# A two-layer transformer kernel on one Trainium2 core: the first loads, bias tables and unused products ahead of the first product group

## The chip, the cores and the metric

The kernel runs on one core of a Trainium2 chip. The metric is the time of one execution on the device, in microseconds (us). Three runs of the kernel before gave 3019.22, 3019.79 and 3020.56 us, median 3019.79.

The engines that matter here are PE (TensorE: matrix products and transposes; its weight loads are listed apart as PEld), DVE (VectorE), ACT (ScalarE), POOL (GpSimd) and SP (which only issues DMAs). ACT and POOL issue DMAs too.

## The reference

One token block of 256 tokens with 2048 features goes through two layers. Layer 1 is an attention mixer with a compressed branch, a selected-block branch, a window branch and a sliding-window branch, all with relative-position biases, followed by a product-key mixture of 16384 experts. Layer 2 mixes attention and a state-space scan and ends in a gated feed-forward net. The beginning is what the change touches:

```python
def hybrid_mixer(xn, w_in, ..., rel_bias, w_out):
    (q_a, kc, vc, ks, vs, kw, vw, gate_a, q_b, k_b, v_b) = jnp.split(xn @ w_in, offs, axis=-1)
    ...
    bias_a = rel_bias[:, :NSA_HEADS].reshape(REL_BUCKETS, GA, NSA_HPG).astype(f32)
    def token_bias(table, dist):
        return table[rel_bucket(dist)].transpose(2, 3, 0, 1)
    ...
    lg_c = jnp.einsum('bqghd,bcgd->bghqc', qa, kc_c, preferred_element_type=f32) * scale
    p_cmp = masked_softmax(lg_c + token_bias(bias_a, dist_c), dist_c >= 0)

h = h + hybrid_mixer(rmsnorm(h, attn_norm[l]), w_in[l], ...)
```

`xn @ w_in` is the first product: x (256 x 2048) is normed, scaled by a gain and multiplied by a matrix of 2048 rows.

## The kernel before, in words

All weights stream through SBUF in tiles of 128 x 2048 floats (1 MB), two tiles at a time (`raw[0]`, `raw[1]`). A tile is two halves of 128 x 1024. Each half is split by ACT into a rounded part `high` (`split_high`, L2235) and by DVE into the rest `low` (`split_low`, L1303); there are four buffers of each. PE then makes three products per block (high by high, high by low, low by high; `mm3`, all recorded at L647). Eight halves make a product group of `w_in_t`; halves 0 to 7 are group 0, halves 8 to 15 group 1. A wait chain ties the engines together: SP loads the next tile into a raw buffer when the second half in it has been split (`low_ready`); ACT splits half h when PE has used half h-4 (`half_used`) and its tile has landed; PE takes a half when `low_ready` says so. DVE and ACT run their instructions in program order.

The activations come from x. x is loaded in four quarters of 512 features (`load_x`, L568). PE turns each quarter by 8 transposes of 128 x 128 (`turn_x`, L1031, four for the 128 tokens i = 0 and four for i = 1, with the identity out of `turn_consts`). DVE multiplies the gain in (`x_gain`, L1519), ACT rounds (`x_high`, L2367) and DVE takes the rest (`x_low`, L1527). Quarter q serves halves 2q and 2q+1 of group 0. `x_gain(q)` takes both turns of a quarter at once.

Two products make the bias tables: `distance_table` is one product of 34 rows with 384 columns; `cmp_tables` is 15 products of a 34-row, 128-column stationary block by 16 columns (30 matrix instructions). Their inputs are three small loads (`bias_rows`, `c_onehot_rev`, `c_onehot_cmp`; 4.2, 51.0 and 70.1 KB) that POOL issues. The results go out by DVE copies L1546, L1550 and L1551. DVE, between the two splits of quarter 3 and after, and ACT, with two row squares L2260 (`square_rows`), also prepare the norm's factor.

POOL paces the loads of `cmp_w1` by PE: piece n is issued when PE has used half n-1 (L2798), and after the last piece four small loads follow (L2800, the last is `valid_c`); DVE waits for all of them before it fills `cmp_in` (L1586), and PE waits for that (`compress`).

PE's program at the start is, in order: wait for `turn_consts` (which ACT loads), turns 0 and 1, `distance_table`, turns 2 and 3, then group 0, in which turns 4 and 5 stand behind half 0, turns 6 and 7 behind half 1 and `cmp_tables` behind half 2.

Of the kernel before, what the change touches and what calls it, by code (L numbers as in the profile page):

```python
# [34 lines left out]
P = 128  # L35
T = 256
# [3 lines left out]
TILE = 2048  # L40
RAW = 2
HALF = TILE // 2
# [3 lines left out]
N = 512  # L46
# [60 lines left out]
def build(nc, ins, out):  # L107
    ctx = ExitStack()
    with ctx:
# [3 lines left out]
        def sem(name):  # L113
            return ctx.enter_context(nc.semaphore(name))
# [186 lines left out]
        gate_rows = places[:, 0:T]  # L301
        x_diagonal = places[:, N:N + T].rearrange("p (i t) -> p i t", i=TT)
        X_QUARTERS = 4
        SPREAD_BANK = 6
        dt_rows = logits2[:, 1, 0:T]

# [30 lines left out]

        x_landed = [sem(f"x_landed{q}") for q in range(X_QUARTERS)]
        turn_consts_landed = sem("turn_consts_landed")
        tables_wanted = sem("tables_wanted")  # L340
        consts_landed = sem("consts_landed")
        tables_landed = sem("tables_landed")
# [216 lines left out]
        def _(sp):  # L559
# [6 lines left out]
            def load_x(q):  # L566

                sp.dma_start(resid[:, :, N * q:N * (q + 1)], ins["x"][0].rearrange("(i p) d -> p i d", p=P)[:, :, N * q:N * (q + 1)]  # L568
                             ).then_inc(x_landed[q], 16)
# [22 lines left out]
                sp.dma_start(gates_in[:, j, :, :, :], gates_dram[:, :, bass.ds(4 * n + 2 * j, 2), :].rearrange("q p e t -> p q e t")  # L592
                             ).then_inc(mix_landed[j], 16)

            load_x(0)
            load_quad("w_in_t", 0, 0)
            load_x(1)
            load_quad("w_in_t", 0, 1)
            load_x(2)
# [43 lines left out]
        def _(pe):  # L643
# [378 lines left out]
            def turn_x(n):  # L1022

                quarter, i = n // TT, n % TT
                if i == 0:
                    pe.wait_ge(x_landed[quarter], 16)
                if n >= 4:
                    pe.wait_ge(turned_read, n - 3)
                for j in range(4):
                    c = 4 * quarter + j  # L1030
                    m = pe.transpose(bank[:, 4 + n % 4, P * j:P * j + P], resid[:, i, P * c:P * c + P], ident[:, :])  # L1031
                m.then_inc(turned, 1)
# [12 lines left out]

            def turns_and_scale(p):

                if p < 2:
                    turn_x(4 + 2 * p)
                    turn_x(5 + 2 * p)  # L1050
                elif p == 2:
                    cmp_tables()
                elif p == QUAD - 1:
                    pe.wait_ge(consts_landed, CONST_DMAS)
                    pe.wait_ge(x_scale_placed, TT)
                    pe.wait_ge(turned_read, 8)
                    for i in range(TT):
                        m = mm(bank[:, SPREAD_BANK, P * i:P * i + P], ones[:, :], x_diagonal[:, i, :])
                    m.then_inc(x_scale_spread, 1)

            pe.wait_ge(turn_consts_landed, 16)
            turn_x(0)
            turn_x(1)
            distance_table()
            turn_x(2)
            turn_x(3)
            product_group("w_in_t", 0, 0, 4, turns_and_scale,
# [209 lines left out]
        def _(dve):  # L1277
# [245 lines left out]
            def x_low(q):  # L1523
# [2 lines left out]
                dve.wait_ge(turned_high, TT * (q + 1))  # L1526
                dve.tensor_tensor(act_low[:, two, :], act_whole[:, two, :], as_f32(act_high[:, two, :]), ALU.subtract).then_inc(turned_parts, TT)  # L1527

            dve.memset(stat[:, 0:1], 0.0).then_inc(tables_wanted, 1)
            dve.memset(cbias[:, 0, :, :], NEG)  # L1530
            note(dve.memset(cbias[:, 1, :, N_CMP:], NEG))
            dve.memset(cmp_k[:, :, :], 0.0)
            dve.memset(cmp_in[:, :, :, :, :], 0.0).then_inc(cmp_dve, 1)
            dve.wait_ge(turn_consts_landed, 16)
            x_gain(0)
            split_low(half("w_in_t", 0))
            x_low(0)
            split_low(half("w_in_t", 1))
            for q in range(1, X_QUARTERS):
                x_gain(q)  # L1540
# [682 lines left out]
        @block.scalar  # L2223
        def _(act):
            prime(act, [*gates_copied, gelu_done])
            act.dma_start(turn_consts[:, :], ins["turn_consts"]).then_inc(turn_consts_landed, 16)
            act.wait_ge(tables_wanted, 1)
            act.activation(stat[:, 0:1], stat[:, 0:1], ACT.Copy)

            def split_high(h):  # L2230

                b, r, which, used = h
                act.wait_ge(raw_landed[r], 16 * used + 16)
                act.wait_ge(half_used[b], used + PRIMED)
                act.activation(high[b][:, :], raw[r][:, HALF * which:HALF * (which + 1)], ACT.Copy  # L2235
                               ).then_inc(high_ready[b], 1)
# [130 lines left out]
                act.activation(act_high[:, 4 * q:4 * q + 4, :], act_whole[:, 4 * q:4 * q + 4, :], ACT.Copy).then_inc(turned_high, TT)  # L2367

            x_squares = q1.rearrange("p c t -> p (c t)").rearrange("p (i d) -> p i d", i=TT)
            split_high(half("w_in_t", 0))  # L2370
            for q in range(X_QUARTERS):
                x_high(q)
                if q == X_QUARTERS - 1:
                    for part_ in range(X_QUARTERS):
                        act.wait_ge(x_landed[part_], 16)
                    square_rows(0, x_squares)
                if q:
                    split_high(half("w_in_t", 2 * q))
                if q == X_QUARTERS - 1:
                    square_rows(1, x_squares)  # L2380
                split_high(half("w_in_t", 2 * q + 1))
                if q == 2:
                    act.wait_ge(tables_copied, 1)
                    act.dma_start(bias_dram[:].rearrange("(h j) -> h j", j=3 * P), by_distance[0:2 * HEADS, :]).then_inc(bias_stored, 16)
# [396 lines left out]

        @block.gpsimd
        def _(pool):
            for dst, name in TABLES:
                pool.dma_start(dst, ins[name]).then_inc(tables_landed, 16)
            for q in range(X_QUARTERS):
                pool.wait_ge(x_landed[q], 16)
            for dst, name in CONSTS:
# [139 lines left out]
```

## Time and profile before

| | |
|---|---|
| median of the runs | 3019.79 us |
| profiled execution, first to last instruction (its span) | 3021.1 us |
| PE busy | 2993.0 us, 99% |
| DVE busy | 2024.4 us, 67% |
| ACT busy | 1546.4 us, 51% |
| DMA, mean | 204 GB/s |

The profiled execution has no other time than its span, which is 1.3 us above the median of the runs. PE is busy for all but 28 us of it. PE's busy time says that something was in the array, not that it ran at full speed; and a wait on another engine costs nothing as long as PE is not the one that waits.

### The profile page before, as it was taken

How to read it: one execution, taken by the hardware profiler on the slowest of the kernel's cores; microseconds unless marked ns; L12 is line 12 of the kernel's file. 1: busy time of each engine (PE TensorE's matmuls, PEld its weight loads, DVE VectorE, ACT ScalarE, POOL GpSimd, SP SyncE). 2: the span in 40 equal slices, each digit the busy share in tenths (PEclk: the TensorE clock that was granted, in tenths of full speed). 3: DMA queues.
4: the chain of work that ended last, by engine and by line, in shares of the span. 5: the costliest groups of instructions: out<-in, count | busy, mean ns of one | idle time of the engine just before them, and what ended most of it. 6: DMA issues, size and time to landing. Idle time of an engine off the chain costs nothing.

```text
span 3021.1 us, 44942 instructions
## 1 busy us (share of the span) xinstructions
PE 2993.0 (99%) x16710; PEld 2587.3 (86%) x16710; DVE 2024.4 (67%) x2723; ACT 1546.4 (51%) x2159; POOL 20.5 (1%) x42
## 2 busy tenths in 40 slices
PE   8999999999999999999999999999999999999999
PEld 8887998888888888888888888988889888888887
DVE  5776679967888865555555555776666677777443
ACT  4565434556777654444444444544555555555333
POOL 2000000000000000000000000000000000000000
PEclk9999999999999999999999999999999999999999
DMA  7444445665667767666666666434454555555555
GB/s 272 138 149 153 170 162 199 213 219 205 218 228 251 248 236 265 241 240 240 239 241 242 243 243 215 171 139 167 149 185 170 193 186 189 193 180 195 195 181 181
DMA packets 138981, 615.21 MB, mean 204 GB/s; under 512 B 12990, under 2 KB 50063, under 8 KB 73969
## 3 DMA queue, kind: packets, MB, share of 16 engines
q1 hardware_dynamic: 126976, 583.05, 54.9%
q10 hardware_dynamic: 9440, 21.93, 2.0%
q0 software_dynamic: 2464, 8.89, 0.9%
q8 instruction: 63, 1.03, 0.1%
q14 instruction: 38, 0.30, 0.0%
HBM read 578.13 MB, written 36.49 MB: 203 GB/s over the span
## 4 chain that ended last, share of the span: by engine, by line
PE 93%; DVE 2%; DMA 2%; ACT 2%; issue 1%; POOL 0%; DVEq 0%; ACTq 0%; SPq 0%; POOLq 0%
PE bank L647 92%; DVE low L1303 1%; ACT high L2235 1%; DMA raw<-in_experts_u_t 1%; PE bank L938 0%; PE bank L737 0%; DMA raw<-in_w_down_t 0%; DMA raw<-in_experts_v_t 0%; DMA big<-in_c_onehot_cmp 0%; DMA big<-in_c_valid 0%; ACT big L2293 0%; DVE resid L1888 0%; DVE big L1674 0%; PE bank L1031 0%; ACT big L2267 0%
## 5 line engine op out<-in xcount | busy, mean ns | idle before, releaser
L1303 DVE TENSOR_TENSOR low<-raw,high 128x1024 fp32r<-128x1024 f32 x1008 | 1228.4, 1222 | 858.9 <-ACT high L2235 856.9
L2235 ACT ACTIVATE high<-raw 128x1024 fp32r<-128x1024 f32 x1008 | 1058.4, 1057 | 1168.6 <-PE bank L647 797.0
L647 PE MATMUL bank<-act_both,high 128*128 128x512 f32 (+1 forms) x5088 | 1167.9, 358 | 5.4 <-DVE low L1303 3.0
L647 PEld LDWEIGHTS bank<-act_both,high 128*128 128x128 f32 x5088 | 876.4, 190 | 128.0 <-issue 12.7
L647 PE MATMUL bank<-act_both,low 128*128 128x256 f32 x4240 | 713.9, 283 | 0.0
L647 PEld LDWEIGHTS bank<-act_both,low 128*128 128x128 f32 x4240 | 626.4, 191 | 33.1
L647 PE MATMUL bank<-high,weighed_high 128*128 128x512 f32 x1024 | 398.5, 389 | 1.7 <-DVE weighed_low L1781 1.7
L647 PE MATMUL bank<-high,weighed_low 128*128 128x512 f32 x1024 | 398.4, 389 | 0.0
L647 PE MATMUL bank<-low,weighed_high 128*128 128x512 f32 x1024 | 398.3, 389 | 0.0
L647 PE MATMUL bank<-high,act_both 128*128 128x512 f32 (+1 forms) x960 | 308.7, 392 | 1.4 <-ACT big L2404 1.4
L647 PEld LDWEIGHTS bank<-high,weighed_high 128*128 128x128 f32 x1024 | 192.2, 188 | 41.7 <-issue 1.8
L647 PEld LDWEIGHTS bank<-low,weighed_high 128*128 128x128 f32 x1024 | 192.2, 188 | 39.9
L647 PEld LDWEIGHTS bank<-high,weighed_low 128*128 128x128 f32 x1024 | 192.2, 188 | 39.9
L647 PEld LDWEIGHTS bank<-high,act_both 128*128 128x128 f32 x960 | 180.1, 188 | 37.8 <-issue 1.9
L647 PE MATMUL bank<-low,act_both 128*128 128x512 f32 (+1 forms) x480 | 185.4, 386 | 0.0
L647 PE MATMUL bank<-high,ff_high 128*128 128x512 f32 x352 | 137.2, 390 | 1.7 <-DVE low L1303 1.7
L647 PE MATMUL bank<-low,ff_high 128*128 128x512 f32 x352 | 137.0, 389 | 0.0
L647 PE MATMUL bank<-high,ff_low 128*128 128x512 f32 x352 | 137.0, 389 | 0.0
L647 PEld LDWEIGHTS bank<-low,act_both 128*128 128x128 f32 x480 | 90.3, 188 | 16.9 <-issue 0.7
L647 PE MATMUL bank<-big 128*32 128x128 f32 (+10 forms) x852 | 98.5, 319 | 6.3 <-ACT big L2303 1.6
L647 PEld LDWEIGHTS bank<-big 128*128 128x128 f32 (+5 forms) x852 | 71.9, 163 | 26.5 <-issue 9.6
L2170 DVE SCALAR_TENSOR_TENSOR taps<-bank,conv,taps 128x255 f32<-128x255 f32 (+1 forms) x176 | 72.5, 474 | 25.7 <-ACT taps L2744 25.7
(285 smaller groups left out, 1934.8 us busy)
## 6 DMA issues: line engine op xcount, KB each, us to landing
raw<-in_experts_u_t SPq DMA_DIRECT2D x128, 1024.0 KB, 5.1
raw<-in_experts_v_t SPq DMA_DIRECT2D x128, 1024.0 KB, 4.8
raw<-in_w_up_t SPq DMA_DIRECT2D x88, 1024.0 KB, 4.8
raw<-in_w_in_t SPq DMA_DIRECT2D x68, 1024.0 KB, 4.8
raw<-in_w_down_t SPq DMA_DIRECT2D x44, 1024.0 KB, 4.8
raw<-in_w_out_t SPq DMA_DIRECT2D x32, 1024.0 KB, 4.8
raw<-in_peer_wq_t SPq DMA_DIRECT2D x16, 1024.0 KB, 4.8
hidden_dram<-big SPq DMA_DIRECT2D x64, 256.0 KB, 2.8
```

Source lines behind the costliest of these rows:

```text
L647: return pe.matmul(out_, lhs_t, rhs, start=start, stop=stop, skip_group_check=True)
L1303: dve.tensor_tensor(low[b][:, :], raw[r][:, HALF * which:HALF * (which + 1)], as_f32(high[b][:, :]), ALU.subtract).then_inc(low_ready[b], 1)
L2170: m = dve.scalar_tensor_tensor(taps[:, j, q, tap:T], plain, w[:, 4 * q + 2 - tap:4 * q + 3 - tap], taps[:, j, q, tap:T], ALU.mult, ALU.add)
L2235: act.activation(high[b][:, :], raw[r][:, HALF * which:HALF * (which + 1)], ACT.Copy).then_inc(high_ready[b], 1)
```

## The change: what it does

- PE begins with six products of 128 x 128 x 128 (12 matrix instructions) on a block of ones, whose result in bank 7 nothing reads. DVE fills the block first (`warm_ready`).
- The first quarter of x is loaded in two pieces, by tokens: 0 to 127 (`x_rows_landed`) and 128 to 255 (`x_landed[0]`). `turn_consts` is loaded by SP between the two (before: by ACT).
- The first weight tile is loaded as two halves, with a semaphore each.
- ACT issues the three table loads that POOL issued.
- DVE and ACT treat the first quarter of x as two blocks by tokens (`column_gain`, `column_high`, `column_low`, 128 x 512 each) instead of one of 128 x 1024. DVE now does both `low` blocks ahead of `split_low` of half 0; ACT does both `high` blocks ahead of `split_high` of half 0.
- `distance_table` stands behind turn 0, and `cmp_tables` behind turn 1, ahead of turns 2 and 3 and of all products. Turns 4 and 5 now stand behind half 1, turns 6 and 7 behind half 2.

```diff
@@ sync
-            load_x(0)
-            load_quad("w_in_t", 0, 0)
+            sp.dma_start(resid[:, 0, 0:N], ins["x"][0, 0:P, 0:N]).then_inc(x_rows_landed, 16)
+            sp.dma_start(turn_consts[:, :], ins["turn_consts"]).then_inc(turn_consts_landed, 16)
+            sp.dma_start(resid[:, 1, 0:N], ins["x"][0, P:T, 0:N]).then_inc(x_landed[0], 16)
+            sp.dma_start(raw[0][:, 0:HALF], ins["w_in_t"][0, :, 0:HALF]).then_inc(first_half_landed, 16)
+            sp.dma_start(raw[0][:, HALF:TILE], ins["w_in_t"][0, :, HALF:TILE]).then_inc(raw_landed[0], 16)
@@ tensor: turns_and_scale, called behind half p of group 0
-                if p < 2:
-                    turn_x(4 + 2 * p)
-                    turn_x(5 + 2 * p)
-                elif p == 2:
-                    cmp_tables()
+                if p in (1, 2):
+                    turn_x(2 + 2 * p)
+                    turn_x(3 + 2 * p)
...
+            pe.wait_ge(warm_ready, 1)
+            for _ in range(WARM):
+                mm(bank[:, 7, 0:P], places[:, 0:P], places[:, P:2 * P])
             pe.wait_ge(turn_consts_landed, 16)
             turn_x(0)
+            distance_table()
             turn_x(1)
-            distance_table()
+            cmp_tables()
             turn_x(2)
             turn_x(3)
@@ vector
+            dve.memset(places[:, 0:2 * P], 1.0).then_inc(warm_ready, 1)
             dve.memset(stat[:, 0:1], 0.0).then_inc(tables_wanted, 1)
...
             dve.wait_ge(turn_consts_landed, 16)
-            x_gain(0)
+            column_gain(0, act_whole, 0)
+            column_gain(0, act_whole, 1)
+            column_low(0, act_whole, 0)
+            column_low(0, act_whole, 1)
             split_low(half("w_in_t", 0))
-            x_low(0)
             split_low(half("w_in_t", 1))
@@ scalar
-            act.dma_start(turn_consts[:, :], ins["turn_consts"]).then_inc(turn_consts_landed, 16)
+            for dst, name in TABLES:
+                act.dma_start(dst, ins[name]).then_inc(tables_landed, 16)
...
-            split_high(half("w_in_t", 0))
+            column_high(0, act_whole, 0)
+            column_high(0, act_whole, 1)
+            split_high(half("w_in_t", 0), first_of_all=True)
             for q in range(X_QUARTERS):
-                x_high(q)
+                if q:
+                    x_high(q)
@@ gpsimd
-            for dst, name in TABLES:
-                pool.dma_start(dst, ins[name]).then_inc(tables_landed, 16)
```

The order on PE at the start of its program. `taps` is the block of ones, `big` holds the bias tables' inputs, `resid` is x, `act_both,high` are the products. Before:

```order
L642 UNCONDITIONAL_BRANCH
L1031 MATMUL bank<-turn_consts,resid 128x128 x8
L647 MATMUL bank<-big 32x384
L1031 MATMUL bank<-turn_consts,resid 128x128 x8
L647 MATMUL bank<-act_both,high 128x256 x2
L647 MATMUL bank<-act_both,low 128x256
```

With the change:

```order
L649 UNCONDITIONAL_BRANCH
L654 MATMUL bank<-taps 128x128 x6
L1040 MATMUL bank<-turn_consts,resid 128x128 x4
L654 MATMUL bank<-big 32x384
L1040 MATMUL bank<-turn_consts,resid 128x128 x4
L654 MATMUL bank<-big 128x16 x15
L1040 MATMUL bank<-turn_consts,resid 128x128 x8
L654 MATMUL bank<-act_both,high 128x256 x2
```

The six unused products come first, the first eight turns are parted by `distance_table`, and the 15 products of `cmp_tables` stand ahead of turns 2 and 3.

The order on DVE after its memsets, with the semaphores that each row waits for. Before:

```order
L1519 TENSOR_TENSOR act_place<-bank,turn_consts 128x2x4x128 [waits turned,turn_consts_landed]
L1303 TENSOR_TENSOR low<-raw,high 128x1024 [waits high_ready0]
L1527 TENSOR_TENSOR act_both<-act_place,act_both 128x4x256 [waits turned_high]
L1303 TENSOR_TENSOR low<-raw,high 128x1024 [waits high_ready1]
L1519 TENSOR_TENSOR act_place<-bank,turn_consts 128x2x4x128 [waits turned]
```

With the change:

```order
L1321 TENSOR_TENSOR act_place<-bank,turn_consts 128x4x128 [waits turned,turn_consts_landed]
L1321 TENSOR_TENSOR act_place<-bank,turn_consts 128x4x128 [waits turned]
L1328 TENSOR_TENSOR act_both<-act_place,act_both 128x4x128 [waits turned_high] x2
L1314 TENSOR_TENSOR low<-raw,high 128x1024 [waits high_ready0]
L1314 TENSOR_TENSOR low<-raw,high 128x1024 [waits high_ready1]
L1530 TENSOR_TENSOR act_place<-bank,turn_consts 128x2x4x128 [waits turned]
```

The first quarter's work is in four half-size instructions, and all of it now stands ahead of the two weight splits; what follows from quarter 1 on is as before.

## Rows read from the trace of the kernel before

**Rows 1.** The page: busy us of each engine and their share of the span.

```profile
PE 2993.0 (99%) x16710; PEld 2587.3 (86%) x16710; DVE 2024.4 (67%) x2723; ACT 1546.4 (51%) x2159; POOL 20.5 (1%) x42
```

**Rows 2.** Waits of PE, whole run: who waited for whom: us, times, longest.

```profile
PE bank L1031 <- DMA turn_consts<-in_turn_consts: 6.2, 1, 6.2
PE bank L647 <- DMA big<-in_c_onehot_cmp: 1.3, 1, 1.3
PE bank L647 <- DVE big L1586: 0.7, 1, 0.7
```

**Rows 3.** Chain that ended last, first 120 us: start us, us, what.

```profile
2.45 6.91 DMA big<-in_c_onehot_cmp
...
9.40 1.48 PE bank L647 x2
...
12.78 4.62 PE bank L647 x24
17.40 0.88 PE bank L1031 x8
18.27 2.88 PE bank L647 x24
...
63.27 0.28 issue
...
65.66 5.59 DMA big<-in_c_valid
...
75.40 40.40 PE bank L647 x430
```

**Rows 4.** Timeline, first 30 us: start us, us, engine, what [idle before <- releaser].

```profile
6.17 1.97 PE L1031 MATMUL bank<-turn_consts,resid 128*128 128x128 f32 x8 [6.17 <-DMA turn_consts<-in_turn_consts]
...
8.28 1.22 DVE L1519 TENSOR_TENSOR act_place<-bank,turn_consts 128x1024 f32<-128x1024 f32 x1 [3.97 <-PE bank L1031]
...
13.30 0.41 PE L647 MATMUL bank<-act_both,low 128*128 128x256 f32 x1
...
13.69 1.22 DVE L1519 TENSOR_TENSOR act_place<-bank,turn_consts 128x1024 f32<-128x1024 f32 x1
...
16.41 0.28 PE L647 MATMUL bank<-act_both,low 128*128 128x256 f32 x1
...
17.24 1.03 PE L1031 MATMUL bank<-turn_consts,resid 128*128 128x128 f32 x8
...
20.04 1.20 DVE L1519 TENSOR_TENSOR act_place<-bank,turn_consts 128x1024 f32<-128x1024 f32 x1
...
24.81 3.52 PE L647 MATMUL bank<-big 34*128 34x16 f32 x30
...
28.26 0.50 PE L647 MATMUL bank<-act_both,high 128*128 128x256 f32 x2
```

**Rows 5.** Windows: stretch, us, busy us (instructions) PE, PEld, DVE, ACT, POOL, PEclk, DMA share, GB/s.

```profile
12.60:15.80 3.20, 3.20 (x15) 3.09 (x15) 2.31 (x3) 0.80 (x1) 0.00 (x0) 1.00 0.92 289
```

**Rows 6.** DMA issues within the first us: KB, us from issue to landing.

```profile
resid<-in_x SPq DMA_DIRECT2D x1, 512.0 KB, 5.2
turn_consts<-in_turn_consts ACTq DMA_DIRECT2D x1, 120.0 KB, 5.2
```

**Rows 7.** Timelines of ACT, DVE and POOL, 36 to 66 us.

```profile
37.24 1.06 ACT L2235 ACTIVATE high<-raw 128x1024 fp32r<-128x1024 f32 x1 [0.30 <-PE bank L647]
...
49.54 1.06 ACT L2235 ACTIVATE high<-raw 128x1024 fp32r<-128x1024 f32 x1 [4.43 <-DMA raw<-in_w_in_t]
...
38.34 1.23 DVE L1303 TENSOR_TENSOR low<-raw,high 128x1024 fp32r<-128x1024 f32 x1 [0.52 <-ACT high L2235]
...
50.63 2.36 DVE L1303 TENSOR_TENSOR low<-raw,high 128x1024 fp32r<-128x1024 f32 x2 [2.08 <-ACT high L2235]
...
55.01 0.54 POOL L2798 DMA_DIRECT2D big<-in_cmp_w  x1 [2.31 <-PE bank L647]
...
63.55 0.54 POOL L2798 DMA_DIRECT2D big<-in_cmp_w  x1 [2.31 <-PE bank L647]
```

More of the change, by code:

```diff
@@ L303, in build @@
         X_QUARTERS = 4
+        WARM = 6
         SPREAD_BANK = 6
@@ L339, in build @@
         turn_consts_landed = sem("turn_consts_landed")
+        first_half_landed = sem("first_half_landed")
+        x_rows_landed = sem("x_rows_landed")
+        warm_ready = sem("warm_ready")
         tables_wanted = sem("tables_wanted")
@@ L1024, in turn_x @@
                 quarter, i = n // TT, n % TT
-                if i == 0:
+                if n == 0:
+                    pe.wait_ge(x_rows_landed, 16)
+                elif i == 0 or n == 1:
                     pe.wait_ge(x_landed[quarter], 16)
@@ L2225, in _, with split_high @@
             prime(act, [*gates_copied, gelu_done])
-            act.dma_start(turn_consts[:, :], ins["turn_consts"]).then_inc(turn_consts_landed, 16)
+            for dst, name in TABLES:
+                act.dma_start(dst, ins[name]).then_inc(tables_landed, 16)
             act.wait_ge(tables_wanted, 1)
             act.activation(stat[:, 0:1], stat[:, 0:1], ACT.Copy)
-            def split_high(h):
+            def split_high(h, first_of_all=False):
                 b, r, which, used = h
-                act.wait_ge(raw_landed[r], 16 * used + 16)
+                if first_of_all:
+                    act.wait_ge(first_half_landed, 16)
+                else:
+                    act.wait_ge(raw_landed[r], 16 * used + 16)
                 act.wait_ge(half_used[b], used + PRIMED)
```

## The prediction

> **What bounds the kernel now.** I read the page first: PE is busy 99% of the span [rows 1], so the time is PE's program plus the 28 us in which it waits. The waits say where those are: 6.2 us at the very start, for `turn_consts`, 1.3 us for the last bias table and 0.7 us for the fill of `cmp_in` belong to the stretch that the change touches [rows 2]. Nothing later is edited, and whatever follows waits for PE or for engines that PE paces, so I ask by how much the change moves PE in the first 76 us.
>
> The chain shows PE's course [rows 3]. The last table, issued by POOL at 2.45, lands at 9.36 and releases `distance_table` (1.48 us). Turns 2 and 3 follow, and half 0 begins at 12.78. Half 0 takes 4.62 us, half 1 (24 matrix instructions too) only 2.88 us. The timeline shows the same in one instruction: a product by 256 columns shows 0.41 us at 13.30 and 0.28 us at 16.41; eight turns take 1.97 us at 6.17 and 1.03 us at 17.24 [rows 4]. The column of the granted clock reads 1.00 (2.4 GHz) even in the slow stretch [rows 5], so this trace does not record that PE ran at half rate, 1.2 GHz; the durations do. Ahead of the faster rate, reached near 16 us, PE had done about 3.3 us of dense products; ahead of those, 3.4 us of one table product and eight turns had been followed by no rise [rows 3, 4]. That is all that the trace says of what brings the rate up, and the forecast hangs on it.
>
> A second chain runs close behind PE: x_gain, x_high, x_low, the splits, and the load of the next tile once a raw buffer is split. In group 0 it is limited by itself, not by PE: x_gain of quarters 1, 2 and 3 start at 13.69 and 20.04 and then as DVE comes free [rows 4]. Its nearest approach to PE is at half 12. The tile's load landed at 49.54, and the first of two splits from 50.63 ended near 51.8 (half of 2.36 us later) [rows 7]. PE started half 12 at about 54.7: POOL's piece at 55.01 was released by PE's use of half 11, and such an issue follows PE by 0.28 us [rows 3, 7]. So PE can come forward by 2.9 us before it has to wait there, as long as the second chain stays where it is.
>
> **The change part by part.** *Unused products.* DVE's fill ends near 2.1 us (a 128x256 block; estimate from its place as the first instruction), and 12 instructions at 1.97/8 = 0.25 us each, the slow rate of the turns [rows 4], take 2.95 us, so they end at 5.0. Nothing could run before the data: both the first x quarter and `turn_consts` take 5.2 us from issue [rows 6]. They cost nothing by themselves; the question is only what rate they leave.
>
> *First loads.* SP issues 256 KB of x, then `turn_consts`. One was 512 KB and landed near 5.95, the other 120 KB by ACT near 6.15 [rows 4, 6]. Bounds for turn 0 are 5.2 and 6.5 us; I take 5.9, since the first piece has half the bytes but `turn_consts` now stands behind it.
>
> *Tables by ACT.* The trace has no such load from ACT in this place. Nearest rows: `turn_consts` by ACT took 5.2 us, the table by POOL 6.9 us [rows 3, 6]. The third issue from ACT is at about 1.8 us, so bounds are 7.0 and, if it comes no sooner than before, 9.4 us. I take 8.0, between them, because they compete with x for the DMA engines.
>
> *Order on PE.* If the rate is the fast one from turn 0 on: turn 0 takes 0.44 (half of 0.88) and ends at 6.35; `distance_table` 0.74 (half of 1.48) ends at 8.74; turn 1 at 9.2; `cmp_tables`, 3.52 us where it stood at the fast rate [rows 4], at 12.7; turns 2 and 3 at 13.6. Half 0 starts at 13.6, later than before, but `cmp_tables` is done and half 0 takes 2.88 and not 4.62. Three halves and eight turns later (3 x 2.88 + 2 x 0.88 = 10.4) half 3 starts at 24.0. Before it started at 28.26 [rows 4]: a lead of 4.3 us. The split of quarter 0 is not in the way: gain, high, low of the second block behind turn 1 (0.6 us each), the split of half 0 by ACT and DVE, end near 12.8.
>
> *The second chain.* Here the lead is cut. x_gain(1) waits for turn 3 (13.7 at best) and DVE's two splits (about 13.85) and before began at 13.69: +0.15. x_gain(2) waits for turn 5, which the change puts one half later: 13.6 + 2 x 2.88 + 0.88 = 20.25, plus 0.14 of release as at 8.14 to 8.28 [rows 4]: 20.4 against 20.04, so +0.4. x_gain(3) is again DVE's own. From there on all splits, squares and tile loads of this chain are those of before, 0.4 us later, less up to 0.3 us that ACT waited for PE at 37.24 [rows 7]. So half 12 lets PE come forward by 2.9 - 0.4 = 2.5 us, not 4.3; the rest becomes waits of PE in group 1, near halves 10 to 12. Bounds of this term: tables at 7.0 leave DVE's chain in place or slightly early, 2.9 to 3.3 us; tables at 9.4 move turn 5 to 21.7 and give 1.1.
>
> *What follows.* POOL's last pieces are released by PE's use of half 14 (63.27), `valid_c` lands, DVE fills, PE goes on at 75.40 [rows 3]. All of this follows half 14 by a constant 12.1 us, so the lead is carried over, and the 0.7 us of waiting stays. POOL, freed of three issues, waits for x anyway.
>
> Sum in the likeliest case: 3021.1 - 2.5 = 3018.6 for the profiled execution, **3017.3** against the median, which lies 1.3 lower. Its own range is 3016.2 to 3018.9.
>
> **A rule beside the rows.** For `cmp_tables` at the slow rate, which rival 1 needs, the rows give 3.52 x 1.97/1.03 = 6.7 us, the ratio of eight turns at both rates [rows 4]. The Trainium skill, page "TensorE: Matmul & The Clock Gate", section LDWEIGHTS, gives a load of P columns as P/1.2 ns whatever the rows and without a slower case, about 107 ns for each of the 30 loads here, 3.2 us at either rate. By that rival 1 would shrink to some +1.2 us. The turns, each with a weight load of 128 columns, took 0.25 us at one rate and 0.13 at the other, which speaks against reading it so.
>
> **The rivals.**
> 1. *The unused products don't bring the rate up, and `cmp_tables` runs slow in front of everything* (slower). For it: 3.4 us of busy PE before 12.78 raised nothing [rows 3], and 2.95 us of products are fewer than the 3.3 us that stood before the rise. Turn 0 ends at 6.9, `distance_table` at 9.5, turn 1 at 10.5, `cmp_tables` at 17.1, turn 3 at 19.1. Half 0 takes 4.62 as before, so turn 5 ends at 19.1 + 4.62 + 2.88 + 0.88 = 27.5, x_gain(2) starts 7.5 us later than at 20.04, the second split chain is 7.5 us late at half 12 and PE 7.5 - 2.9 = 4.6 us late: **3024.4**. With `cmp_tables` at 3.52 it is +1.5, with tables at 9.4 it is +6.0. It decides as soon as x_gain(2) is more than 2.9 us late, that is turn 5 later than 22.8.
> 2. *The rate is up, but the tables land no earlier.* 125 KB took 6.9 us from POOL [rows 3], so size isn't what sets it, and from ACT they compete with SP's loads. Landing at 9.4 gives 3018.7; a landing later still, by 1 us, gives 3019.7. The Trainium skill, page "DMA: Bandwidth & Descriptors", section on why a DMA increments its semaphore by 16, has a rule for this mechanism: a DMA issued from ACT or SP is spread over the largest number up to 16 that divides the slowest dimension, which is 2 of 16 engines for 34 rows. No row here shows how many engines a load used.
> 3. *The rate rises during `cmp_tables`*: turn 3 near 16, turn 5 near 22.7, x_gain(2) 2.8 late, PE neither early nor late: **3019.7**.
> 4. *The second chain doesn't hold PE.* The tile for half 12 took about 10 us to land (its load follows the split from 38.34, and it landed at 49.54 [rows 7]), which other transfers may have stretched; if it comes sooner, PE keeps more of its 4.3 us: **3015.5**.
>
> **How the numbers follow.** Chances: forecast 0.42, rival 1 0.33, rival 2 0.10, rival 3 0.08, rival 4 0.07. The range 3015.3 to 3024.6 leaves out a little over half of rival 1's upper part and the far side of rival 4, under 0.2 together. The likeliest case and its rivals have both signs, hence its own range above. 0.2% is 6.0 us, about what a measurement of this kernel can tell from no change; no case but rival 1 with late tables reaches it, and a gain of 6 us would take more than the whole lead of 4.3 us. So: faster 0.03, same 0.89, slower 0.08.
>
> **What would show it.** In the changed profile: turn 0 starts at 5.9 and its four transposes take 0.5 us and not 1.0; `distance_table` shows 0.74 us; `cmp_tables` 3.5 us and not 6.7; the first product by 256 columns shows 0.28 us; half 0 starts near 13.6 and half 3 near 24.0; x_gain(2) starts near 20.4; PE has new waits for DVE's split of a half in group 1, about 1.8 us together; PE resumes after the fill of `cmp_in` near 72.9 and not 75.4. The prediction is wrong if the first turns are slow, if the tables land after 9.4, or if the rate, once up, falls again in the pause between the unused products and the data.

## The result, and the profile after

The changed kernel is slower: median 3023.95 us of 21 runs (3022.33 to 3029.80) against 3019.79 us of 21 runs of the kernel before (3018.28 to 3023.07). The ratio is 1.0014, with a 95% interval of 1.0008 to 1.0020 (here and below the ratios are estimated from all the runs and can differ from the quotient of two medians by 0.0002): a loss of 4.2 us, real but under the 0.2% that the chances were given for. Forecast was 3017.3, a small gain.

The waits of PE over the whole run in the profile after (us, times, longest), which answer to [rows 2]:

```profile
PE bank L654 <- DMA big<-in_c_onehot_cmp: 4.1, 1, 4.1
PE bank L654 <- DVE low L1314: 2.8, 2, 2.5
...
PE bank L654 <- DVE taps L1540: 2.1, 1, 2.1
...
PE bank L654 <- DVE big L1600: 0.5, 1, 0.5
```

The wait of 6.2 us for `turn_consts` is gone, and 2.1 us for the block of ones stand in its place; the wait for the tables has grown from 1.3 to 4.1 us. Summed, PE waits less at the start than before. The loss is in what PE calls busy. The timeline of PE, first 34 us, answers to [rows 4]:

```profile
2.12 2.93 PE L654 MATMUL bank<-taps 128*128 128x128 f32 x12 [2.12 <-DVE taps L1540]
4.98 1.12 PE L1040 MATMUL bank<-turn_consts,resid 128*128 128x128 f32 x4
10.18 1.48 PE L654 MATMUL bank<-big 34*32 34x384 f32 x2 [4.09 <-DMA big<-in_c_onehot_cmp]
11.59 1.12 PE L1040 MATMUL bank<-turn_consts,resid 128*128 128x128 f32 x4
12.64 6.58 PE L654 MATMUL bank<-big 34*128 34x16 f32 x30
19.15 1.97 PE L1040 MATMUL bank<-turn_consts,resid 128*128 128x128 f32 x8
20.77 0.78 PE L654 MATMUL bank<-act_both,high 128*128 128x256 f32 x2
...
24.33 0.28 PE L654 MATMUL bank<-act_both,low 128*128 128x256 f32 x1
...
31.80 1.04 PE L1040 MATMUL bank<-turn_consts,resid 128*128 128x128 f32 x8
32.59 0.48 PE L654 MATMUL bank<-act_both,high 128*128 128x256 f32 x2
```

Turn 0 begins 1.2 us earlier than before and runs at the slow rate all the same; so do `distance_table` (1.48 us, as before), turn 1, and `cmp_tables`, 6.58 us for the 30 instructions that took 3.52 behind half 2. Half 0 begins at 20.77 instead of 12.74, and the rate rises during it as it did before, 3.6 us after its first product (0.28 us for 256 columns at 24.33).

The chain that ended last, up to where PE goes on behind the fill of `cmp_in` (start us, us, what), answers to [rows 3]:

```profile
1.84 8.29 DMA big<-in_c_onehot_cmp
...
10.18 1.48 PE bank L654 x2
11.66 1.05 PE bank L1040 x4
12.71 6.51 PE bank L654 x30
19.22 1.90 PE bank L1040 x8
21.12 7.09 PE bank L654 x48
28.21 0.89 PE bank L1040 x8
29.19 1.24 DVE act_place L1530
...
65.54 6.63 DMA raw<-in_w_in_t
72.19 1.07 ACT high L2253
73.29 1.23 DVE low L1314
74.51 1.05 DVE big L1589 x2
75.57 0.33 DVE big L1590
75.98 0.17 DVE big L1600
...
80.05 40.04 PE bank L654 x427
```

Most of the loss on PE can be read off: half 0 starts 8.0 us late. Of that 0.8 us is the table's landing (10.13 instead of 9.36), 1.05 us turn 1, which now stands behind the table, and 6.5 us `cmp_tables`, together 8.3, less 0.3 us by which half 0 follows turn 3 more closely. In return 3.5 us of `cmp_tables` are gone from behind half 2, and the rest of the way from half 0 to half 3 is 0.2 us shorter: half 3 starts at 32.59 instead of 28.26, 4.3 us late. A wait of 0.25 us for DVE's split of a half at 41.70 comes on top. PE takes up work after the fill of `cmp_in` at 80.05 instead of 75.40, 4.65 us later, and the medians differ by 4.2.

The chain shows one thing more: behind turn 5 it does not run through PE but through the second chain, DVE, ACT and the tile loads. The fill of `cmp_in` needs two things, the load of `valid_c`, which follows PE, and DVE itself, which must first have split half 18 and done L1589 and L1590. Before, DVE came free at 68.9 and then stood idle for 2.5 us until `valid_c` landed at 71.25. In this profile the two end together: `valid_c` was issued at 70.44 and took 5.4 us, that is until 75.84, and DVE came free at 75.89. PE's side is 4.6 us later than before, DVE's 7.0 us, and the whole slack between them is used up.

The spans of the two profiles are nearly the same, 3021.3 and 3021.1 us. That is not the change: a run's time is 1.8 us more than its span (3023.07 for the profile after), so the profiled execution of before was a late one of its kind, near 3022.9 (an estimate: its span and the same 1.8 us). It had 4.7 us of waits for `low` where the one after had 2.8, and a wait of 1.7 us for `weighed_low` that the one after did not have, all behind the stretch that the change touches. The stretch itself is what has to be compared.

### The profile page after: what moved, and what is told of

It reads as the page before. It is cut to its first block, busy times and chain, and to the rows that moved or that the text cites. A ratio compares the mean times of both kernels' runs of the same rounds, so it can differ in the third digit from the quotient of the medians.

```text
span 3021.3 us, 44970 instructions
## 1 busy us (share of the span) xinstructions
PE 2998.1 (99%) x16722; PEld 2592.8 (86%) x16722; DVE 2025.6 (67%) x2726; ACT 1546.6 (51%) x2160; POOL 19.0 (1%) x39
## 4 chain that ended last, share of the span: by engine, by line
PE 94%; DVE 2%; ACT 2%; DMA 1%; issue 1%; ACTq 0%; DVEq 0%; SPq 0%
PE bank L654 93%; DVE low L1314 1%; ACT high L2253 1%; DMA raw<-in_w_in_t 1%; PE bank L945 0%; PE bank L744 0%; DMA big<-in_c_onehot_cmp 0%; ACT big L2311 0%; DVE resid L1902 0%; DVE big L1688 0%; PE bank L1040 0%; ACT big L2321 0%; PE bank L820 0%; ACT big L2278 0%; DVE big L1600 0%
```

## The experiments

Below, "resumes" is the start of PE's products behind the fill of `cmp_in` (75.40 before, 80.05 after). It sums up the first stretch in one number, free of what varies later, but it is not PE's own course alone. In four runs (without the unused products, the order alone, the tables by POOL, and the tables in 32 and 2 rows) `valid_c` landed 1.7 to 2.1 us before DVE reached the fill, so that there the second chain sets it; PE's wait for the fill is 1.3 to 1.6 us in these four, 0.7 before and 0.5 in the changed kernel. Times are medians of 11 runs each; in each batch the kernel before was run along, with medians of 3020.17, 3020.65, 3020.42 and 3020.36 us.

**The rate and the order, first batch.** The theory (A) was that the order on PE is at fault, since `cmp_tables` runs slow ahead of everything; the rival (B) was that the loads are.

`cmp_tables` back behind half 2, `distance_table` left behind turn 0:

```diff
-                if p in (1, 2):
-                    turn_x(2 + 2 * p)
-                    turn_x(3 + 2 * p)
+                if p < 2:
+                    turn_x(4 + 2 * p)
+                    turn_x(5 + 2 * p)
+                elif p == 2:
+                    cmp_tables()
...
             turn_x(1)
-            cmp_tables()
```

> The changed kernel with cmp_tables back behind half 2 and turns 4 to 7 back behind halves 0 and 1; distance_table stays behind turn 0. In the changed kernel PE resumes after the fill of cmp_in at 80.05 us, in the kernel before at 75.40. Theory A (the loss is cmp_tables at the slow rate ahead of all products, 6.6 us instead of 3.5): half 0 is then limited by the first quarter's blocks on DVE (second block behind turn 1 at 12.7) and starts near 16.3 instead of 21.1, x_gain(2) near 24 instead of 29.2, and PE resumes at 78.5 to 79. Theory B (the loss is the loads: tables, x and weights land later, and the order on PE does not matter): PE resumes at 80 as in the changed kernel. Time: A 3022.5, B 3024.

Measured: 3024.80 us, ratio 1.0013 (1.0004 to 1.0022), PE resumes at 82.38. The median is near B's 3024, the resumption is later than both forecasts. Half 0 starts at 16.07, as A said, but something new costs more than was won. PE's timeline of this run:

```profile
16.64 0.41 PE L654 MATMUL bank<-act_both,low 128*128 128x256 f32 x1
...
26.02 0.28 PE L654 MATMUL bank<-act_both,low 128*128 128x256 f32 x1
...
28.73 4.40 PE L654 MATMUL bank<-big 34*128 34x16 f32 x30
33.66 0.41 PE L654 MATMUL bank<-act_both,low 128*128 128x256 f32 x1
...
38.08 0.28 PE L654 MATMUL bank<-act_both,low 128*128 128x256 f32 x1
```

The rate had risen by half 1, fell again during the 15 small products (4.40 us instead of 3.52), and the products behind them ran slow to 38. Here the column of the granted clock records it; the windows of this run (stretch, us, busy of PE, PEld, DVE, ACT, POOL, PEclk, DMA share, GB/s):

```profile
24.00:28.00 4.00, 4.00 (x36) 4.00 (x36) 2.75 (x3) 2.96 (x3) 0.54 (x1) 1.00 0.93 346
28.00:32.00 4.00, 4.00 (x33) 3.87 (x32) 2.75 (x4) 1.49 (x2) 0.54 (x1) 0.89 0.65 218
32.00:36.00 4.00, 4.00 (x19) 3.96 (x19) 2.12 (x2) 4.00 (x4) 0.00 (x0) 0.50 0.54 225
```

0.50 is 1.2 GHz, 1.00 is 2.4 GHz, and in the last window 19 instructions ended where 35 did in the kernel before.

The whole order on PE as before, the rest changed:

```diff
             turn_x(0)
-            distance_table()
             turn_x(1)
-            cmp_tables()
+            distance_table()
```

(and the turns and `cmp_tables` in group 0 as above)

> The changed kernel with the whole order on PE as before (turns 0 and 1, distance_table, turns 2 and 3, cmp_tables behind half 2); loads, blocks and unused products stay changed. Theory A (order on PE at the slow rate): distance_table waits for its tables (10.1 us) but turn 1 does not stand behind it, DVE and ACT do the first quarter early, half 0 starts near 13.7 as against 12.78 before, and PE resumes at 76 to 76.5; time 3020.5 to 3021. Theory B (loads): little changes from the changed kernel's 80.05 and 3024.

Measured: 3022.52 us, ratio 1.0010 (1.0001 to 1.0019), PE resumes at 80.60, where A forecast 76 to 76.5. Half 0 starts at 14.3, so up to there A holds; then the rate falls in `cmp_tables` in this profile too (4.64 us) and stays down for the next half. The median lies 1.5 to 2 us above A's; how many of the runs had such a fall, one profile can't say.

Without the six unused products:

```diff
             pe.wait_ge(warm_ready, 1)
-            for _ in range(WARM):
-                mm(bank[:, 7, 0:P], places[:, 0:P], places[:, P:2 * P])
```

> The changed kernel without the six unused products. Theory A (they end at 5.0 us and leave no faster rate, since all turns and tables behind them ran slow): every later row stays where it is within 0.2 us, PE resumes at 80.0, time 3024 within 0.5. Rival: they bring the rise forward (the rise came 2.6 us after half 0 began in the changed kernel, 3.3 us after in the kernel before): half 0 takes up to 0.7 us longer and PE resumes up to 0.7 us later.

Measured: 3024.60 us, ratio 1.0015 (1.0006 to 1.0024). `cmp_tables` takes 6.58 us and half 0 starts at 20.55, as with them, and the rate rises 3.6 us after half 0's first product, as with them. So the six products do nothing in this kernel that these runs could tell. PE resumes at 80.71, 0.7 us later than in the changed kernel, with a wait for the fill of 1.4 us instead of 0.5: DVE began the fill at 76.68 and not at 75.98, since the tile for half 18 landed at 72.94 and not at 72.19.

Eight more unused products where PE waited for the tables:

```diff
             turn_x(0)
+            for _ in range(8):
+                mm(bank[:, 7, 0:P], places[:, 0:P], places[:, P:2 * P])
             distance_table()
```

> The changed kernel with eight more unused products (16 matrix instructions, 3.9 us at the slow rate) between turn 0 and distance_table, where PE waited 4.1 us for the tables. If dense products without a long pause are what was missing, the rate rises before the tables land: distance_table shows 0.74 us, cmp_tables 3.5 instead of 6.6, half 0 starts near 15.5 to 16 instead of 21.1, x_gain(2) near 22.3 and PE resumes near 75 to 75.5, time near 3019.5. If unused products of this form never raise the rate, cmp_tables stays at 6.6 and PE resumes at 80 or, since the fill ends at 10.0, at most 0.2 later; time 3024.

Measured: 3022.32 us, ratio 1.0006 (0.9997 to 1.0015), PE resumes at 79.36. PE's timeline:

```profile
5.21 0.68 PE L1040 MATMUL bank<-turn_consts,resid 128*128 128x128 f32 x4 [0.15 <-DMA turn_consts<-in_turn_consts]
5.73 1.95 PE L654 MATMUL bank<-taps 128*128 128x128 f32 x16
9.93 0.83 PE L654 MATMUL bank<-big 34*32 34x384 f32 x2 [2.25 <-DMA big<-in_c_onehot_cmp]
10.69 0.66 PE L1040 MATMUL bank<-turn_consts,resid 128*128 128x128 f32 x4
11.28 5.82 PE L654 MATMUL bank<-big 34*128 34x16 f32 x30
17.03 1.97 PE L1040 MATMUL bank<-turn_consts,resid 128*128 128x128 f32 x8
```

In this execution the rate was up from turn 0 on (0.68 us for four transposes instead of 1.12), held over a pause of 2.25 us, and was lost inside `cmp_tables`, which still took 5.82 us. The granted clock stood at 1.00 until 12.0 and at 0.50 from 12.25 on, about 0.8 us into `cmp_tables`. So the rate that my forecast asked for from turn 0 on can be had, and `cmp_tables` runs slow all the same. Whether its small products let the rate fall here, or the pause that had ended 2.2 us earlier, this run does not separate. The tables landed at 9.9, not at the 8.0 of the forecast.

**The parts alone, second batch.** The order alone, in the kernel before:

```diff
-                if p < 2:
-                    turn_x(4 + 2 * p)
-                    turn_x(5 + 2 * p)
-                elif p == 2:
-                    cmp_tables()
+                if p in (1, 2):
+                    turn_x(2 + 2 * p)
+                    turn_x(3 + 2 * p)
...
             turn_x(0)
-            turn_x(1)
             distance_table()
+            turn_x(1)
+            cmp_tables()
```

> The kernel before with only PE's order changed (distance_table behind turn 0, cmp_tables behind turn 1, turns 4 to 7 one half later). Tables land at 9.4 as before. At the slow rate: distance_table ends at 10.9, turn 1 at 11.9, cmp_tables at 18.5, turns 2 and 3 at 20.4; half 0 starts near 20.5 and is slow until the rate rises; PE resumes near 79 to 79.5. Theory A (the order is the main cause): 3023 to 3023.5, most of the loss of 4.2 us. If loads and tables were the main cause, PE resumes near 76 and the time is at most 3021.5.

Measured: 3023.65 us, ratio 1.0009 (1.0000 to 1.0018), PE resumes at 79.87. PE's timeline has the same rows as the changed kernel's, 0.8 us earlier:

```profile
9.39 1.48 PE L647 MATMUL bank<-big 34*32 34x384 f32 x2 [2.19 <-DMA big<-in_c_onehot_cmp]
10.81 1.11 PE L1031 MATMUL bank<-turn_consts,resid 128*128 128x128 f32 x4
11.85 6.58 PE L647 MATMUL bank<-big 34*128 34x16 f32 x30
```

The order by itself gives most of the loss: 3.0 us by the medians of this batch, and by the resume 4.5 us, of which 0.9 is a longer wait for the fill (1.6 instead of 0.7). That wait is the second chain's: `valid_c` landed near 74.2, but DVE, late by the split of half 18, began the fill at 75.84. The run moves `distance_table`, `cmp_tables` and turns 4 to 7 together and does not say what each of them costs.

What is left without order and tables:

```diff
@@ scalar
-            for dst, name in TABLES:
-                act.dma_start(dst, ins[name]).then_inc(tables_landed, 16)
@@ gpsimd
+            for dst, name in TABLES:
+                pool.dma_start(dst, ins[name]).then_inc(tables_landed, 16)
```

(in the changed kernel, with PE's whole order as before)

> The changed kernel with PE's order as before and tables by POOL: what is left of the change is the x and weight loads in pieces, turn_consts by SP, the first quarter in blocks, and the unused products. If the loss is order plus tables, this equals the kernel before within 1 us: 3019.5 to 3021, half 0 starts at 12.5 to 13.5. If the pieces and blocks cost something by themselves (two half-size instructions instead of one on DVE and ACT, both ahead of the weight split), half 0 starts after 13.5 and the time is above 3021.

Measured: 3020.67 us against 3020.65, ratio 1.0000 (0.9991 to 1.0009), half 0 at 13.31. The pieces, the blocks and the unused products together cost and bring nothing that shows (the interval leaves room for 2.7 us either way). Turn 0 began at 4.85, but turns 2 and 3 waited 1.3 us for the second quarter of x. This profile resumes late, at 78.17, because the rate fell behind `cmp_tables` once more:

```profile
25.18 3.52 PE L654 MATMUL bank<-big 34*128 34x16 f32 x30
...
29.68 0.28 PE L654 MATMUL bank<-act_both,low 128*128 128x256 f32 x1
30.03 0.41 PE L654 MATMUL bank<-act_both,low 128*128 128x256 f32 x1
```

Between this run and the one with PE's order restored only the issuer of the tables differs. With the tables from ACT the median was 2.3 us above its batch's, with the tables from POOL 0.0, and half 0 started at 14.31 against 13.31. So with PE's order as before, issuing the three loads from ACT costs something; 1.0 us of it shows ahead of half 0, the rest is not explained. With the changed order, the tables from POOL (the next run) and from ACT (the changed kernel) are 3.1 and 4.2 us above their batches, a difference within the noise.

The tables by POOL, all else changed (the loop with the three loads moved back from ACT to POOL):

> The changed kernel with the three tables issued by POOL again. In the changed kernel the last table took 8.3 us from ACT and landed at 10.1, and the third and fourth quarter of x and the first two weight tiles landed about 2.2 us later than before (POOL's wait for x ended at 18.39 instead of 16.22). Theory C (34 rows issued from ACT are served by few of the 16 DMA engines, which delays whatever queues behind them there): POOL's wait for x ends at 16 to 16.5, the table lands near 9.3, PE runs 0.8 us earlier, turns 0.7 us earlier than that where they waited for x. Rival: the delay of x comes from the smaller pieces (five issues instead of two ahead of the second quarter): x stays at 18.4. PE resumes after the fill of cmp_in near 79 (C) or 80 (rival), 3023 or 3024.

Measured: 3023.77 us, ratio 1.0011 (1.0002 to 1.0020), PE resumes at 81.17. C falls in this form: the wait for x still ends late (18.28), and the tables landed at 10.4, no earlier than from ACT. The later x belongs to the loads in pieces.

The tables by ACT in 32 and 2 rows:

```diff
-            for dst, name in TABLES:
-                act.dma_start(dst, ins[name]).then_inc(tables_landed, 16)
+            for piece in (slice(0, BUCKETS), slice(BUCKETS, BUCKETS + 2)):
+                for dst, name in TABLES:
+                    act.dma_start(dst[piece], ins[name][piece]).then_inc(tables_landed, 16)
```

(and PE waits for the count of six loads instead of three)

> The changed kernel with each table loaded by ACT in two pieces, rows 0 to 31 and rows 32 and 33 (six issues). Theory C (34 rows are spread over 2 engines, 32 rows over 16): the last table lands near 7 to 7.5 instead of 10.1, POOL's wait for x ends near 16.3, distance_table starts near 7.5, cmp_tables ends near 16 instead of 19.2, half 0 starts near 18, PE resumes near 77 to 77.5, time near 3021.5. Rival (tables from ACT are late because they share the engines with SP's loads, whatever their rows): they land at 10 or later, since six issues take longer than three, and nothing is gained: 3024.

Measured: 3022.32 us, ratio 1.0007 (0.9998 to 1.0016), PE resumes at 78.52. `distance_table` starts at 8.61, with six issues instead of three, where it started at 9.70 to 10.39 in the six profiles with 34 rows from ACT; POOL's wait for x ends at 17.20. The median is 1.7 us above its batch's, against 4.2 for the changed kernel. So the split of the rows does matter: by 1.1 to 1.8 us where the table is used, less than C's figure and more than the rival's.

**Can the fall be avoided, third batch.** `cmp_tables` spread, two of its products behind each block of halves 0 to 3, in the kernel before:

```diff
-                elif p == 2:
-                    cmp_tables()
...
-            def cmp_tables():
-                for c in range(N_CMP):
+            def cmp_tables(k):
+                if 2 * k >= N_CMP:
+                    return
+                for c in range(2 * k, min(2 * k + 2, N_CMP)):
...
+            product(b, [...], (act_high, act_low), 4, turns_and_scale, ..., after=cmp_tables)
```

> The kernel before with the 15 products of cmp_tables spread over group 0, two behind each block of weights of halves 0 to 3, instead of 15 in a row behind half 2. In three of four profiles with the 15 in a row behind half 2 PE fell to half rate at their end and the next half took 2 to 3 us longer; in the profile of before it did not. Theory D (15 tiny products in a row let the rate fall, in a good part of the executions): the profile shows no fall, PE resumes near 75.4 to 75.9, and the median is 1 to 1.5 us below that of before with a narrower spread: near 3019.0, highest under 3022. Rival (the falls come at random, or the price is in the products themselves): median and spread as before, 3020.2.

Measured: 3020.83 us against 3020.42, ratio 1.0002 (0.9993 to 1.0011). No fall in its profile, but each pair of products stands at 0.61 us, and PE resumes at 76.94, not 75.4 to 75.9. By the rows, the eight groups take 4.7 us together where the 15 in a row took 3.52. The range of the 11 runs is 3.9 us, that of the 27 runs of before 5.3. D's gain did not come.

The same spread in the changed kernel, `distance_table` left behind turn 0:

> The changed kernel with cmp_tables spread over halves 0 to 3 and turns 4 to 7 back behind halves 0 and 1; distance_table stays behind turn 0, tables by ACT, unused products kept. It differs from the run with cmp_tables back behind half 2 (PE resumed at 82.4, 3024.8) by the spread alone. Theory D: no fall of the rate after half 2, half 0 starts near 16.3, PE resumes near 78.5 to 79, median 3021.5 to 3022. Rival (the fall in that run had another cause): 82 and 3024.8 again.

Measured: 3025.01 us, ratio 1.0015 (1.0006 to 1.0024), PE resumes at 84.34. D is wrong here outright: with small products mixed into halves 0 to 2 the rate did not rise until 29.07, 13.1 us after the first product of half 0; in the other thirteen profiles it took 1.6 to 5.0 us, and in the two others with the spread it had come before the first pair.

The spread with PE's order as before, tables in 32 and 2 rows by ACT, no unused products:

> The changed kernel with PE's order as before except that cmp_tables is spread over halves 0 to 3, with tables by ACT in 32 and 2 rows, and without the unused products: the best of the loads and of the order. Turn 0 starts near 5.0, distance_table near 8.0 to 8.6, turn 2 waits for the second quarter of x until 11.5 to 12, half 0 starts near 13.5, PE resumes near 76. If the early turn_consts and tables are worth something it is at or below the kernel with the spread alone, 3018.5 to 3019; if the later second quarter (12.6 instead of 10.5) decides, it is 0.5 to 1 us above it.

Measured: 3022.12 us, ratio 1.0008 (0.9999 to 1.0017). PE resumes at 76.32, as forecast, yet the median is 1.3 us above the spread alone. Its runs reach from 3019.32 to 3027.19; one profile can't say which of them had a slower start. That stays open.

**Dense unused products alone, last run**, in the kernel before:

```diff
+            pe.wait_ge(warm_ready, 1)
+            for _ in range(8):
+                mm(bank[:, 7, 0:P], places[:, 0:P], places[:, P:2 * P])
             pe.wait_ge(turn_consts_landed, 16)
             turn_x(0)
             turn_x(1)
+            for _ in range(3):
+                mm(bank[:, 7, 0:P], places[:, 0:P], places[:, P:2 * P])
             distance_table()
```

(DVE fills the block of ones first, as in the changed kernel.)

> The kernel before with unused products added alone: eight (16 matrix instructions) from the start, where PE waits for turn_consts until 6.1, and three between turn 1 and distance_table, where it waited 1.3 us for the tables. Nothing else is changed. In eight profiles with six products ahead of turn 0 the turn behind them was fast in two (0.66 us instead of 1.1), and in both the rate fell again before half 0. Theory A': more of them, with shorter pauses, keep the rate up more often, but turns and small products in between let it fall: half 0 begins at 12.7 as before, and is fast in this profile or not; the median is 0 to 1.5 us below that of before. Rival (unused products are worth nothing or delay turn 0 and the tables when they run slow): 3020.4 to 3021, half 0 slow from 12.7 to 13.3 on.

Measured: 3019.43 us against 3020.36, ratio 0.9997 (0.9988 to 1.0006): not told apart from no change. PE's timeline:

```profile
2.13 3.57 PE L648 MATMUL bank<-taps 128*128 128x128 f32 x16 [2.13 <-DVE taps L1535]
...
9.37 0.83 PE L648 MATMUL bank<-big 34*32 34x384 f32 x2 [1.50 <-DMA big<-in_c_onehot_cmp]
10.41 1.09 PE L1032 MATMUL bank<-turn_consts,resid 128*128 128x128 f32 x8 [0.21 <-DMA resid<-in_x]
12.70 0.77 PE L648 MATMUL bank<-act_both,high 128*128 128x256 f32 x2 [1.20 <-DVE act_both L1533]
```

The rate was up for the table and for turns 0 to 3; then PE waited 1.2 us for DVE and began half 0 slow again. Behind `cmp_tables` the rate fell once more (a product of 256 columns showed 0.41 us at 29.44), and PE resumed at 76.17, 0.8 us later than before.

## Why the prediction was wrong

- **"If the rate is the fast one from turn 0 on."** This is the step that failed, and with it the likeliest case. In the changed kernel turn 0 took 1.12 us and `cmp_tables` 6.58. In the eight profiles with six unused products ahead of turn 0, turn 0 was fast in two (0.66 and 0.68 us) and turn 1 in a third (0.66 us), and in all three the rate was down again before half 0. Taking the products out changed nothing that shows. I gave this case 0.42 on a trace that showed 3.4 us of busy PE without a rise, and said so; the row deserved more weight than I gave it.
- **"`cmp_tables` 3.52 us where it stood at the fast rate."** Wrong even with the rate up: in the run with eight more unused products it began fast and took 5.82 us. Behind half 2, the place where it took 3.52 us, the rate fell in it or within 1.5 us behind it in four of five profiles (the kernel before is the fifth). My single trace of before happened to show the better case, at a cost elsewhere of 1.5 to 3.1 us (the 304 matrix instructions from half 2 on took 41.24 us before, 42.73 and 42.74 in the run with loads and blocks alone and in the last one, and 44.32 in the two of the first batch with PE's order restored in part or whole).
- **Tables at 8.0.** They landed at 10.13, outside the bounds of 7.0 to 9.4. Even rival 2, which left them at 9.4, was too kind; only its last line, a landing 1 us later still, comes near.
- **The second chain.** I let it meet PE at half 12. There it did not hold PE: x_gain(2) was 9.1 us late (29.19) and the split of half 9 8.6 us (46.90), but the tile for half 12 landed 6.8 us after that split had ended where it took 10.0 before, so at 54.94, 5.4 us late; PE waited for `low` only 0.25 us up to the fill. Where the two do meet is the fill of `cmp_in`, a place that the prediction took to follow half 14 "by a constant 12.1 us". In the changed profile it is 12.0 us, with DVE's side and PE's within 0.1 us of each other, and over all fourteen profiles it is 11.7 to 13.3. PE's own program, 4.3 us late at half 3 and 4.6 with the one wait, is enough for the loss; in the run with the order alone, PE's own course was 3.6 us late and the second chain added the other 0.9.
- **Rival 1** named what happened, with `cmp_tables` at 6.7 (6.58), resumption 4.6 us late (4.65) and 3024.4 (3023.95). Its 4.6 came from the second chain at half 12, however, where PE did not wait. By PE's own course its numbers give 19.1 + 4.62 + 2 x 2.88 + 2 x 0.88 = 31.2 for half 3, 3.0 us late, where it was 4.3 late, since half 0 began at 20.77 and not at 19.1: the tables landed 2.1 us later than assumed, the turns and `cmp_tables` took 0.4 less. The right total was partly luck.
- **Load pieces and blocks at nothing.** Right, as far as 11 runs can tell: 1.0000 (0.9991 to 1.0009). The early `turn_consts` comes with a later second quarter of x. POOL's wait for x ended at 16.1 to 16.2 in the four profiles with the loads of before, at 17.1 to 18.4 in the ten with pieces.
- **The profiled execution against the median.** I took it for 1.3 us above; it was 3.1. In the forecast this cancels, since that is the median less 2.5 us.
- **The two rules beside the rows.** The Trainium skill, page "TensorE: Matmul & The Clock Gate", section LDWEIGHTS, gives 107 ns for a load of 128 columns whatever the rows. The trace agrees with it at the fast rate alone: the 30 loads of `cmp_tables` took 3.42 us before, 114 ns each, and 6.47 us in the changed kernel, 216 ns each. The Trainium skill, page "DMA: Bandwidth & Descriptors", section "Why a DMA increments its semaphore by 16 and not by 1", gives 2 engines for 34 rows and 16 for 32 when ACT issues them. The gain of 1.1 to 1.8 us from 32 and 2 rows agrees in sign; no view here counts the engines of one load, and tables by POOL were as late once (10.4) and earlier once (9.2).

That the small products, and not something else near them, let the rate fall is not shown by itself: the falls stand in or behind them in four profiles, and the spread, with no fall, brought no gain. Open is also why it falls in some executions and not in others, and how often. The medians say only that the average price differs by order: about 3 us for the order alone.

## What to carry to other kernels

Work that is moved ahead of the first dense products was paid at TensorE's slow rate here, with and without unused products: cost it at the slow duration of the nearest row, not at the one it had in its old place. Fifteen products of 16 columns look like 3.5 us of busy PE, but may also cost the rate of what follows; where such a row stands between dense ones, look at the durations of the products behind it, for the first 1.5 us and more. A wait that is taken away at the head of a kernel is worth only what the next-late load leaves of it: here `turn_consts` came 1.2 us earlier and the second quarter of x up to 2.2 us later. And where two chains end at one place, as at the fill of `cmp_in`, write down the slack of the second one: 2.5 us before, nothing after.

## What the runs showed of the hardware that was not expected

- From the first dense product of half 0 to the first at the fast rate it took between 1.6 and 5.0 us in thirteen profiles, and 13.1 us with small products in between.
- The rate was still up behind pauses of 1.5 us (last run) and 2.25 us (eight more unused products) with nothing on PE. It was lost in a pause of 2.3 us, about 0.4 us after PE had stopped (PE's order restored), and in a wait of 1.2 us behind 8 transposes (last run).
- It was also lost in or up to 1.5 us behind 15 products of 34 rows by 16 columns, in four of the five profiles with these in a row behind half 2, although PE shows busy throughout.
- The granted clock read 1.00 in the slow first stretch of before and of the changed kernel, though the durations were those of half rate; in the runs in which the rate fell after it had risen it read 0.50. A slow start has to be read from durations.
- The 30 weight loads of `cmp_tables` (34 rows, 128 columns, float32) took 114 ns each at the fast rate and 216 ns at the slow one.
- Loads of 34 rows from ACT, split into 32 and 2, let the product behind them start at 8.61 and 8.71 in two profiles, against 9.70 to 10.39 in six with 34 rows, in spite of twice the issues.
